# Hybrid diffusion step on one core: the first modulation panel split in two, block-wise roots and norms, five projection blocks started together

## What was changed

The first panel becomes two of 128 + 128 columns (`PANELS`), the second half with semaphores of its own; the first quarter of `w_in` is loaded between the two. Roots of x are taken after blocks 1, 3 and 4, and each group's norms follow its root; the context block is normalized in two halves of its columns. All five blocks of the q columns are accumulated by `z_first`, in five banks, so `z_rows` does 10 block products in place of 12, with banks that rotate over five. All panels use one bank, the latent transposes one bank, and parts of `z_first` are put between a panel and its columns. Six small loads and the lambda product move behind; the groups of later modulation columns, the rotary rows and the splits move by up to two steps.

```diff
-        GROUP_AT = {g: g - 3 for g in range(3, 3 + KC)}
+        GROUP_AT = {g: g - TB for g in range(TB, TB + KC)}
...
+        PANELS = ((0, P), (P, P), (CHUNK, CHUNK), (2 * CHUNK, CHUNK), (3 * CHUNK, CHUNK))
+        PANEL_OF = (0, 1, 2, 2, 3, 3, 4, 4)
+        MOD_BANK = 4
+        ROOT_ENDS = {1: 0, 3: 2, 4: 4}
+        FIRST_BANKS = (3, 6, 7, 2, 5)
...
+                at, m = PANELS[n]
                 for r in range(4):
-                    j = 4 * n + r
+                    j = 4 * (at // CHUNK) + r
...
-            for n in range(MOD_EARLY):
-                early_panel(n)
+            early_panel(0)
+            ring_in(0)
+            early_panel(1)
+            for n in range(1, MOD_EARLY):
+                early_panel(n + 1)
                 ring_in(n)
...
-            nc.scalar.activation(rt, ssq, ACT.Sqrt, bias=epsc, scale=1.0 / D).then_inc(S["rms1"], 1)
+                if b in ROOT_ENDS:
+                    done = slice(ROOT_ENDS[b], b + 1)
+                    nc.scalar.activation(rt[:, done], ssq[:, done], ACT.Sqrt, bias=epsc, scale=1.0 / D).then_inc(S["rms1"], 1)
...
-            dve.wait_ge(S["rms1"], 1)
-            link(nc.vector.reciprocal(rstd, rt))
-            for b in range(TB):
-                ts(x[:, b, :], x[:, b, :], rstd[:, b:b + 1], None, ALU.mult).then_inc(S["xn_ready"], 1)
+            for n, (b, first) in enumerate(ROOT_ENDS.items()):
+                dve.wait_ge(S["rms1"], n + 1)
+                link(nc.vector.reciprocal(rstd[:, first:b + 1], rt[:, first:b + 1]))
+                for i in range(first, b + 1):
+                    first_norm(i, 0, D if i < CTX else N)
...
             mod_rows_out(0)
-            split_lo(("in", 0, 0))
+            first_norm(CTX, N, N)
             mod_columns(0)
             h_ctx(0)
+            split_lo(("in", 0, 0))
+            h_lo(0)
+            mod_rows_out(1)
+            mod_columns(1)
             h_ctx(1)
-            h_lo(0)
...
-            def z_first(k):
+            def z_first(k, blocks=range(TB)):
...
-                for g, bank in enumerate((3, 6, 7)):
+                for g in blocks:
...
+            h_transposes(0)
             mod_early(0)
             ctx_transposes(0)
-            h_transposes(0)
+            mod_cols(0)
+            mod_early(1)
             h_transposes(1)
-            mod_cols(0)
-            pe.wait_ge(S["lam_prod"], 1)
-            mm(ps[:, 6, 0:1], ones[0:DQ, :], lamp[0:DQ, :], start=True, stop=True)
-            mm(ps[:, 3, 0:1], ones[DQ:P, :], lamp[DQ:P, :], start=True, stop=True).then_inc(S["lam_mm"], 1)
-            mod_early(1)
-            pe.wait_ge(S["lam_cp"], 2)
-            z_first(0)
+            z_first(0, range(1))
             mod_cols(1)
+            z_first(0, range(1, TB))
+            mod_early(2)
             h_transposes(2)
+            z_first(1, range(2))
+            mod_cols(2)
+            z_first(1, range(2, TB))
             h_transposes(3)
-            z_first(1)
-            mod_early(2)
-            z_first(2)
-            mod_cols(2)
+            z_first(2, range(1))
+            mod_early(3)
+            z_first(2, range(1, 3))
+            mod_cols(3)
+            z_first(2, range(3, TB))
...
-            for g in range(3, 3 * TB):
+            for g in range(TB, 3 * TB):
                 z_rows(g)
```

More of the change, by code:

```diff
@@ L174, in build @@
         BY_ROWS = (8, 9)
-        GROUP_AT = {g: g - 3 for g in range(3, 3 + KC)}
-        ROWS = {5: ((8, 0),), 7: ((8, 1),), 9: ((8, 2),), 10: ((8, 3),), 11: ((9, 0),), 12: ((9, 1), (9, 2)), 13: ((9, 3),)}
-        SPLITS = {2: quarters("in", 1, 0, 1), 3: quarters("in", 1, 1, 3), 4: quarters("in", 1, 3, 4)}
+        GROUP_AT = {g: g - TB for g in range(TB, TB + KC)}
+        ROWS = {6: ((8, 0),), 8: ((8, 1),), 9: ((8, 2),), 10: ((8, 3),), 11: ((9, 0),), 12: ((9, 1), (9, 2)), 13: ((9, 3),)}
+        SPLITS = {TB - 1: quarters("in", 1)}
         for i in range(4):
@@ L186, in build @@
         ring = quarters("in", 0)
-        for g in range(2, 3 * TB):
+        for g in range(TB - 1, 3 * TB):
             ring += [("pair", GROUP_AT[g], r) for r in range(2)] if g in GROUP_AT else []
@@ L216, in build, with z_bank @@
         norm_of = {4: "g_post1", 5: "g_post1", 8: "g_pre2", 9: "g_pre2", 10: "g_post2", 11: "g_post2"}
-        crow = work[0:2 * KC, 0:P]
-        vrow = work[0:23, P:2 * P]
+        crow = work[0:3 * KC, 1536:1536 + P]
+        vrow = work[0:15, 1280:1280 + P]
+        PANELS = ((0, P), (P, P), (CHUNK, CHUNK), (2 * CHUNK, CHUNK), (3 * CHUNK, CHUNK))
+        PANEL_OF = (0, 1, 2, 2, 3, 3, 4, 4)
+        EARLY_Q = 4 * len(PANELS)
+        MOD_BANK = 4
+        TURN_BANK = (4, 1)
+        ROOT_ENDS = {1: 0, 3: 2, 4: 4}
+        FIRST_BANKS = (3, 6, 7, 2, 5)
+        def z_bank(g):
+            return FIRST_BANKS[g] if g < TB else (0, 6, 7, 2, 5)[g % TB]
         cols_early = small[:, 0:8]
@@ L223, in early_slot, with panel_sem @@
             return qkv[:, (j % 8) * D:(j % 8 + 1) * D]
-        GROUP_BANK, ROWS_BANK = 2, 4
+        def panel_sem(n, r):
+            return second_half[r] if n == 1 else early[(4 * (PANELS[n][0] // CHUNK) + r) % 8]
+        GROUP_BANK, ROWS_BANK = 3, 4
         first_one = iota[:, 37:69]
@@ L464, in early_panel @@
             def early_panel(n):
+                at, m = PANELS[n]
                 for r in range(4):
-                    j = 4 * n + r
-                    if j >= 8:
-                        sp.wait_ge(S["mod_q"], j - 7)
+                    j = 4 * (at // CHUNK) + r
+                    if n >= 3:
+                        sp.wait_ge(S["mod_q"], 4 * (n - 2) + r + 1)
                     for s in range(2):
-                        o = s * D + n * CHUNK
-                        sp.dma_start(early_slot(j).rearrange("p (k s n) -> p k s n", k=2, s=2)[:, :, s, :],
-                                     w_mod[:, 2 * r:2 * r + 2, o:o + CHUNK]).then_inc(early[j % 8], 16)
+                        o = at % CHUNK
+                        sp.dma_start(early_slot(j).rearrange("p (k s n) -> p k s n", k=2, s=2)[:, :, s, o:o + m],
+                                     w_mod[:, 2 * r:2 * r + 2, s * D + at:s * D + at + m]).then_inc(panel_sem(n, r), 16)
             def quarter_free(q):
@@ L784, in _ @@
             act.dma_start(crow[KC:2 * KC, :], a["c_ctx"].rearrange("(k p) -> k p", p=P)).then_inc(S["cond_in"], 16)
[L785 to L790, removed]
+            act.dma_start(crow[2 * KC:3 * KC, :], a["g_pre1"].rearrange("l (k p) -> (l k) p", p=P)).then_inc(S["cond_in"], 16)
             act.wait_ge(S["zero_pads"], 1)
             act.dma_start(bias_early[0:2, :], a["b_mod"][:, 0:MOD_EARLY * N].broadcast_to([2, MOD_EARLY * N])).then_inc(S["bmod_in"], 16)
-            act.wait_ge(S["cond_in"], 32)
-            nc.scalar.activation(crow, crow, ACT.Silu).then_inc(S["cond_rows"], 1)
+            act.wait_ge(S["cond_in"], 48)
+            nc.scalar.activation(crow[0:2 * KC, :], crow[0:2 * KC, :], ACT.Silu).then_inc(S["cond_rows"], 1)
             act.wait_ge(S["consts"], 9)
@@ L814, in _ @@
                 link(nc.scalar.activation(junk, x[:, b, :], ACT.Square, accum_out=ssq[:, b:b + 1]))
-            nc.scalar.activation(rt, ssq, ACT.Sqrt, bias=epsc, scale=1.0 / D).then_inc(S["rms1"], 1)
+                if b in ROOT_ENDS:
+                    done = slice(ROOT_ENDS[b], b + 1)
+                    nc.scalar.activation(rt[:, done], ssq[:, done], ACT.Sqrt, bias=epsc, scale=1.0 / D).then_inc(S["rms1"], 1)
+            act.dma_start(vrow[0:12, :], a["conv_w"].rearrange("l t (c p) -> (l t c) p", p=P)).then_inc(S["stage_in"], 16)
+            act.dma_start(vrow[12:13, :], a["subln_g"]).then_inc(S["stage_in"], 16)
+            for r, pair in enumerate((("lambda_q1", "lambda_q2"), ("lambda_k1", "lambda_k2"))):
+                for s, name in enumerate(pair):
+                    act.dma_start(vrow[13 + r:14 + r, s * DQ:(s + 1) * DQ], a[name]).then_inc(S["stage_in"], 16)
             def hf_rows(k):
@@ L831, in _ @@
                 split_hi(("in", 0, r))
+                if r == 3:
+                    split_hi(("in", 1, 0))
                 h_chunk(2 * r)
+                if r == 3:
+                    split_hi(("in", 1, 1))
                 h_chunk(2 * r + 1)
@@ L842, in k_out @@
                 b = g - TB + 1 if g < 2 * TB else 0
[L843 removed]
+                nc.scalar.copy(kT[:, :, b * P:(b + 1) * P], ps[:, TURN_BANK[g % 2], :].rearrange("p (h t) -> p h t", h=H)).then_inc(S["qkT"], 1)
             def v_out(b):
                 act.wait_ge(S["z_mm"], 2 * TB + b + 1)
[L847 to L849 removed]
+                nc.scalar.copy(V[:, b + 1, :], ps[:, z_bank(2 * TB + b), :]).then_inc(S["v_done"], 1)
+            split_hi(("in", 1, 2))
+            split_hi(("in", 1, 3))
+            for g in range(TB, 3 * TB):
                 if g >= 2 * TB + 1:
                     v_out(g - 2 * TB - 1)
[L852 removed]
+                if g == TB + 1:
                     q_out(0)
                     q_out(1)
[L855 removed]
```

(158 more changed lines are left out.)

54 lines of the change are left out of this document (29 added, 25 removed).

## The computation

```python
mod = silu(cond) @ w_mod + b_mod                  # (2, 6*1024), cond = c and c_ctx
shift1, scale1, gate1, shift2, scale2, gate2 = split(mod, 6)
h = rmsnorm(x, g_pre1) * (1 + scale1) + shift1    # (640, 1024)
z = h @ w_in                                      # (640, 3072): q | k | v | B | C | u
q, k, v = ...                                     # rotary on q and k of the latent rows
o = concat(diff_attention(q, k, v, lam), B * conv3(C * u)) @ w_o
x = x + gate1 * rmsnorm(o, g_post1)
x = x + gate2 * rmsnorm(hier_moe(rmsnorm(x, g_pre2) * (1 + scale2) + shift2), g_post2)
```

## Baseline

| | |
|---|---|
| time, median of 3 runs | 664.24 us |
| profiled execution, its span | 661.8 us |
| TensorE matmul busy | 637.2 us (96%) |
| TensorE weight load busy | 524.5 us (79%) |
| VectorE busy | 509.4 us (77%) |
| ScalarE busy | 403.0 us (61%) |
| chain that ended last, by engine | PE 85%, DVE 5%, DMA 3%, SP queue 2%, ACT 2% |

### Profiler output for the unedited kernel

How to read it: one execution, slowest core, us unless ns; L and a number is a source line. 1 busy time by engine, 2 the same in 40 slices (tenths; PEclk the granted TensorE clock), 3 DMA queues, 4 the chain that set the end, 5 groups by cost and what they waited for, 6 DMA issues and landing times.

```text
span 661.8 us, 11049 instructions
## 1 busy us (share of the span) xinstructions
PE 637.2 (96%) x3570; PEld 524.5 (79%) x3570; DVE 509.4 (77%) x750; ACT 403.0 (61%) x628; POOL 116.0 (18%) x183
## 2 busy tenths in 40 slices
PE   3999999999999999999999999999999999999993
PEld 0577767889999999888787888888888888888872
DVE  2667566757575766776679899898989999899995
ACT  5552113345555564763347498888888888888873
POOL 2042000166000000100014700000000000280341
PEclk9999999999999999999999999999999999999998
DMA  9975777549211135496398999999999999999776
GB/s 328 386 260 181 267 251 247 168 125 352 64 49 56 57 105 155 133 329 209 128 313 299 381 416 418 420 420 420 420 420 420 420 420 418 412 404 377 299 266 158
DMA packets 77275, 188.18 MB, mean 284 GB/s; under 512 B 7959, under 2 KB 29516, under 8 KB 77236
## 3 DMA queue, kind: packets, MB, share of 16 engines
q1 hardware_dynamic: 65120, 152.07, 61.9%
q0 software_dynamic: 7520, 22.49, 10.0%
q10 hardware_dynamic: 4598, 13.15, 4.9%
HBM read 166.13 MB, written 21.54 MB: 284 GB/s over the span
## 4 chain that ended last, share of the span: by engine, by line
PE 85%; DVE 5%; DMA 3%; SPq 2%; ACT 2%; issue 1%; POOL 1%; ACTq 0%; POOLq 0%; DVEq 0%
PE ps L2183 23%; PE ps L2203 12%; PE ps L1894 10%; PE ps L1918 8%; PE ps L1950 7%; PE ps L1922 5%; PE ps L1994 3%; PE ps L1971 3%; PE ps L1827 2%; PE ps L1985 2%; PE ps L2159 2%; SPq L471 2%; PE ps L1792 1%; PE ps L2220 1%; DMA qkv_mem<-in_w_mod 1%
## 5 line engine op out<-in xcount | busy, mean ns | idle before, releaser
L2183 PE MATMUL ps<-split_ring,split_rows 128*128 128x512 f32 x714 | 167.2, 392 | 0.4 <-DVE split_rows L1612 0.2
L1529 DVE TENSOR_TENSOR split_ring<-qkv_mem,split_ring 128x1024 fp32r<-128x1024 f32 x123 | 142.9, 1224 | 21.5 <-ACT split_ring L993 21.5
L2183 PEld LDWEIGHTS ps<-split_ring,split_rows 128*128 128x128 f32 x714 | 132.7, 188 | 28.8 <-DVE split_ring L1529 0.8
L993 ACT CAST split_ring<-qkv_mem 128x1024 fp32r<-128x1024 f32 x123 | 120.1, 1052 | 9.3 <-ACT catT_mem L1098 9.3
L1918 PE MATMUL ps<-split_rows,split_ring 128*128 128x384 f32 x288 | 87.1, 349 | 0.0
L2203 PE MATMUL ps<-split_ring,split_rows 128*128 128x512 f32 x360 | 86.4, 395 | 0.0
L2203 PEld LDWEIGHTS ps<-split_ring,split_rows 128*128 128x128 f32 x360 | 66.6, 188 | 13.7
L1922 PE MATMUL ps<-split_rows,split_ring 128*128 128x256 f32 x288 | 77.0, 280 | 0.0
L1529 DVE TENSOR_TENSOR split_ring<-raw_ring,split_ring 128x1024 fp32r<-128x1024 f32 x64 | 74.3, 1222 | 0.0
L1894 PE MATMUL ps<-split_ring,split_rows 128*128 128x512 f32 x288 | 68.0, 393 | 0.0
L993 ACT CAST split_ring<-raw_ring 128x1024 fp32r<-128x1024 f32 x64 | 62.4, 1047 | 1.1 <-DMA raw_ring<-in_w_exp_up 1.1
(11 more groups left out here) (372 smaller groups left out, 896.0 us busy)
## 6 DMA issues: line engine op xcount, KB each, us to landing
qkv_mem<-in_w_exp_gate SPq DMA_DIRECT2D x64, 512.0 KB, 8.3
qkv_mem<-in_w_exp_up SPq DMA_DIRECT2D x60, 512.0 KB, 7.1
raw_ring<-in_w_exp_down SPq DMA_DIRECT2D x60, 512.0 KB, 8.1
raw_ring<-in_w_mod SPq DMA_DIRECT2D x26, 512.0 KB, 4.6
qkv_mem<-in_w_mod SPq DMA_DIRECT2D x32, 256.0 KB, 7.1
expert_rows<-catT_mem ACTq DMA_DIRECT2D x14, 512.0 KB, 6.5
expert_rows<-work POOLq DMA_DIRECT2D x26, 256.0 KB, 5.9
raw_ring<-in_w_in SPq DMA_DIRECT2D x12, 512.0 KB, 6.3
```

The costliest lines, as they stand in the source:

```text
L993: nc.scalar.copy(moe_split(tile, j, r, 0), moe_raw(tile, j, r)).then_inc(S["hi"], 1)
L1529: tt(moe_split(tile, j, r, 1), moe_raw(tile, j, r), moe_split(tile, j, r, 0).bitcast(F32), ALU.subtract).then_inc(S["lo"], 1)
L2183: ins = mm(ps[:, j, :], rows[:, s, k * P:(k + 1) * P], moe_split(tile, j, k // 2, m)[:, (k % 2) * N:(k % 2 + 1) * N], start=(k == 0 and s ...
```

## Timing with the edit

The edit cost 0.92% of the run time.

The changed kernel takes 670.38 us (median of 4 runs, 669.56 to 671.23) against 664.06 us: a ratio of 1.0092, 95% interval 1.0073 to 1.011, so 6.3 us slower. The profiled execution has a span of 668.6 us against 661.8.

What follows compares the result with a forecast made beforehand. Loads bound the kernel up to 22.5 us; from 23.48 us TensorE works almost without a break. Terms: 4.0 + 0.3 - 2.3 - 0.4 = 1.6 us less, 662.6 us, range 660.3 to 665.2.

Steps and rivals of the forecast that it cites:

- new small waits of 0.3 to 0.5 us: One bank for all latent transposes and one for all panels may add waits, counted as 0.4 us given back.
- The hole of 0.30 us: TensorE's only break after 23.48 us, ahead of 45.02 us, should go: 0.3 us gained.
- the first projection product at 19.5 us: With half a panel and four norms ahead of the first chunk, this product starts 4.0 us earlier.
- The half panel: At the start, half a panel lands about 2.5 us sooner, by the pace of the four quarters.
- The 1.92 us for the second full panel: Its products, with about 0.4 us of column transposes, move behind the first projection product: 2.3 us given back.
- The later stages: After the beginning, where the chain of waits is TensorE's, they should pass the gain on whole.
- The rival: Half transfers cost the queue like whole ones: loads up to 5.9 us later, TensorE dry near 24 us; no separate chance.

## Afterwards

### Why the prediction was wrong

A gain of 1.6 us was forecast (662.6 us, range 660.3 to 665.2); the kernel became 6.3 us slower, 670.38 us.

**The main cause.** The change put the bias sum of the last modulation panel behind the split of chunk 5 (the sixth of the eight column chunks of h) on VectorE, and that chunk's transposes behind that panel's products on TensorE. TensorE then stood still for 2.43 us at 47.8 us, and at 51 to 53 us the granted clock was 0.50, so that 12 matmuls took 4.40 us in place of 3.0. With that one sum moved ahead again the kernel took 666.46 us, 3.9 us less. The second part is the start: with the first half panel's products taken up ahead of the first transposes of x as well, it took 664.54 us, another 1.9 us. Together that is 5.8 of 6.3 us by the medians; by the ratios to the kernel before, which fell from 1.0092 (1.0073 to 1.011) to 1.0039 (1.002 to 1.0057) and 1.0018 (1.0003 to 1.0033), it is 3.5 and 1.4 us of 6.1. The last two intervals overlap; clearer is the second part in the rows, where the first projection product came at 20.06 us in place of 22.56.

**The step that failed first: new small waits of 0.3 to 0.5 us.** The prediction allowed this much for one bank for all panels and one for all latent transposes, and had no term for VectorE's order against TensorE's. It didn't follow the new order across the engines: TensorE needs the last panel's columns, VectorE has a split in front of that sum, ScalarE feeds the split, and TensorE feeds ScalarE with transposes that it puts late. Measured: a hole of 2.43 us, 1.4 us more for the 12 matmuls behind it and 0.35 us more for the four transposes between (0.95 against 0.60), and besides a wait of 0.72 us (chunk 2's split): 4.9 us behind the first projection product in place of 0.3 to 0.5. Another of 0.79 us (one bank: the second half panel waits for the first's columns) lies ahead of that product. The hole of 0.30 us in the kernel before did go, as forecast.

**The second: the first projection product at 19.5 us.** It came at 22.10 us. The prediction put the end of four norms near 14 us and allowed some 5 us behind it, with no term for a slower TensorE. The norms did end at 14.11 us (the reason given, half of the row of five norms that starts at 13.84 us, would have been 15.5). In the kernel before TensorE had started on the first panel at 11.73 us and ran at the whole rate by 17.30 us. The change lets it start only at 14.25 us, behind the norms of four blocks, and until about 23 us its work took nearly twice as long: 1.94 us for a half panel, which takes 1.07 us at the whole rate. 50 transposes of the identity matrix, read by nobody, ahead of it, or the half panel taken up at 11.30 us, both brought the whole rate back. With the sum moved in both kernels, the 50 transposes cut the stretch from the first transposes of x to the first projection product from 7.85 to 5.90 us and the median from 666.46 to 664.67 us. The Trainium skill, "TensorE: Matmul & The Clock Gate", Part 1 (The HAM clock gate), puts it that "the default state is throttled, and activity releases the throttle". The trace agrees for the hole at 47.8 us, where the granted clock fell to 0.50, and in its durations for the start; with the 50 transposes alone the same hole was followed by the whole rate.

Together the two steps, 2.6 us at the first projection product and some 4.5 us behind it, are 7.1 of the 7.8 us by which the end of the q columns (6.20 us later in place of 1.6 us earlier) missed the forecast.

**What was right.** The half panel landed about as much sooner as forecast: its last quarter was there at 13.55 us in the kernel that takes it up first, against 15.74 us for the whole panel before, 2.2 us in place of 2.5. The 1.92 us for the second full panel, moved behind the first projection product, was paid as forecast. The later stages did hand on what the first ones lost: 6.20 us at the end of the q columns, 6.8 us in the span. The rival, that transfers of half the length cost the queue as much as whole ones and TensorE runs dry, at about 667 us, gave a time nearer the measured one, but not by what happened. In part it was so on the queue:

```profile
3.16 6.54 SPq L487 DMA_DIRECT2D qkv_mem<-in_w_mod  x8
...
10.37 8.18 SPq L487 DMA_DIRECT2D qkv_mem<-in_w_mod  x16
18.59 0.47 SPq L514 DMA_DIRECT2D raw_ring<-in_w_in  x1
```

The eight half transfers of the first half panel took it 6.54 us, as long as eight whole ones before (6.50). The eight of the second and the eight whole ones behind them took 8.18 us, where eight whole ones alone had taken 5.92, and the next load was issued at 18.59 us against 16.58 before: 2.0 us later, not 5.9. TensorE waited for none of it: the second full panel was there when TensorE came to it at 26.45 us, and up to 67 us no wait behind its first transposes of x was for a load.

**Where the forecast gain went.** With both losses mended (the sum moved, the half panel taken up first) the first projection product comes 3.42 us earlier than before, not 4.0, with two hand-overs between the engines of 0.79 and 0.77 us ahead of it. From there to the end of the q columns it takes 39.96 us against 36.98 before, 2.98 us more: 2.3 for the moved panel, as forecast, a hand-over of 0.73 us, and two small sets of transposes that used to lie ahead of the first projection product, less the 0.30 us hole. So the q columns are done 0.44 us earlier than before (60.02 against 60.46 us), not 1.6. The kernel is still slower by a ratio of 1.0018 (1.0003 to 1.0033), 1.1 us in the median, while its profiled execution, the fastest of ten at 663.59 us, has the same span as that of the kernel before, 661.8 us. From the end of the q columns to the first conv product the changed kernel needs 69.19 us against 68.42 us, of which 0.31 us are the lambda products, now between the last two blocks. What the rest of the 1.1 us consists of was not isolated. One candidate was seen in two profiled executions, with the sum moved alone (3.1 us lost) and with the 50 transposes alone (1.6 us): a load of later modulation weights that takes 7.2 to 7.3 us is late for a group that comes 6 us after its buffer is free.

### What to carry to other kernels

When the order of one engine's work changes, follow a full round through all engines in their new order: a sum whose input is ready costs little to do early (0.68 us of VectorE here), but behind an instruction that waits for a later piece of work it stops the engine that needs it. Allow for TensorE's lower rate at the start of a kernel and behind a hole like this one (here 1.94 us for work that takes 1.07, and 4.40 us for work that takes 3.0), unless rows show otherwise, and give it the first work that is there. Moving work into an engine that is already busy frees little: in the kernel before, TensorE had only 0.30 us free between 23.48 and 67 us.

### What the runs showed of the hardware

- The granted clock's column showed 1.00 between 14 and 23 us while the same instructions took nearly twice their time (four transposes 1.09 against 0.60 us). The durations showed the rate there, the column only later in the run.
- The same hole of 2.43 us was followed by a granted clock of 0.50 in the changed kernel, and by the whole rate in the run with the 50 transposes, where it lay 1.2 us earlier (12 matmuls in 4.40 and in 3.00 us). The four runs of the changed kernel have a mean granted clock of 0.991 to 0.993, the twenty runs with the sum moved and without unread transposes 0.995 to 0.997; the runs of the kernel before lie between 0.993 and 0.997, so the mean tells less than the stretch behind the hole.
- Transposes alone raised the rate. Of the 50 unread ones TensorE did six or seven in each microsecond from 9 to 13 us and eleven or twelve after, and the half panel behind them took 1.07 us. The Trainium skill, "TensorE: Matmul & The Clock Gate", Part 4 (PE-mode transpose), states that the full rate does not engage for transposes in transpose mode; for these transposes of 4-byte words the measurement decides.
- From 10 to 20 us, with half panels in pieces of 512 bytes among the loads, 350 GB/s were moved against 387 GB/s before, with pieces of 1 KB. Other loads ran in the same stretch and the piece size wasn't varied alone, so that it is the cause is not shown. It wasn't on the path here.
